# The first unit of a decoder trunk: tile 0 multiplied in plain float32, its halves made later

### What is the reference?

```python
def swiglu(x, w_in, w_out):
    gate, up = jnp.split(x @ w_in, 2, axis=-1)
    return (jax.nn.silu(gate) * up) @ w_out

for i in range(DEPTH):                                   # DEPTH = 2, D_MODEL = 1024, D_FF = 2816
    x = x + 0.5 * swiglu(rmsnorm(x, ln_ff1[i]), w_ff1_in[i], w_ff1_out[i])
    h = rmsnorm(x, ln_mix[i])
    x = x + mixer(h)                                     # i = 0: gated convolution, i = 1: windowed attention
    x = x + 0.5 * swiglu(rmsnorm(x, ln_ff2[i]), w_ff2_in[i], w_ff2_out[i])
return rmsnorm(x, ln_final)
```

### What was edited?

- Unit 0, tile 0: eight plain float32 matmuls of the gained rows (a buffer of their own, `x0g`) by the raw weights, in place of 24 of float32r halves. The hi and lo halves of tile 0's rows, which unit 1 needs, are made behind the split of unit 0.
- Unit 1's raw weights go to `raw_next`, so their load waits for nothing; unit 2's load waits for tile 0's product, too.
- The gain rows of the first norms have a semaphore and a transpose of their own; the other rows follow later.
- The warm-up is 7 matmuls on a constant tile ahead of everything, in place of 18 transposes; a Silu of one column stands ahead of ScalarE's work.
- `squares` of tile 0 is moved ahead of tile 1's hi halves, that of tile 1 behind the last pieces; counts of semaphores are shifted to fit. A memset of GpSimd moves to the convolution.

```diff
-WARM_UP = 18
+WARM_UP = 7
...
+        raw_next = scratch[:, 0:KD * W].rearrange("p (k n) -> p k n", k=KD)
+        x0g = scratch[:, 4096:5120].rearrange("p (k n) -> p k n", k=KD)
+        warm_src = scratch[:, 5120:5248]
...
             sp.dma_start(x[:, 0, :], x_in[0, 0:P, :]).then_inc(x_landed[0], 16)
-            load_in(0, 0, 0, F, (0, 1))
+            load_in(0, 0, 0, F, (0, 1), free=False, landed=first_landed)
             sp.dma_start(x[:, 1, :], x_in[0, P:2 * P, :]).then_inc(x_landed[1], 16)
-            load_in(0, 0, 0, F, (2, 3))
-            load_in(1, 0, UNIT, F + UNIT)
+            load_in(0, 0, 0, F, (2, 3), free=False, landed=first_landed)
+            load_in(1, 0, UNIT, F + UNIT, to=raw_next, free=False)
...
                     load_out(o, s, 0)
+                    if s == 0:
+                        sp.wait_ge(proj_done, 1)
...
+            def first_hi(half):
+
+                act.wait_ge(x0g_ready, half + 1)
+                ks = slice(half * HALF, (half + 1) * HALF)
+                act.activation(xT_hi[:, ks, 0:P], x0g[:, ks, :], ACT.Copy).then_inc(x0_hi_done, 1)
...
-            split_in(0, 0, (0,))
-            norm_hi(0, 0)
-            split_in(0, 0, (1, 2, 3))
+            act.wait_ge(consts_ready, 1)
+            act.activation(warm[:, :], minus_half[:, :], ACT.Silu)
+            split_in(0, 0, (0, 1))
+            squares(0, 0)
             norm_hi(0, 1)
-            squares(0, 0)
+            split_in(0, 0, (2, 3))
             squares(0, 1)
+            for half in range(2):
+                first_hi(half)
...
+            def first_gain(half):
+
+                dve.wait_ge(xT_ps, half + 1)
+                ks = slice(half * HALF, (half + 1) * HALF)
+                dve.tensor_tensor(x0g[:, ks, :], tp4[half], gain_of(0, half), ALU.mult).then_inc(x0g_ready, 1)
+
+            def first_lo(half):
+
+                dve.wait_ge(x0_hi_done, half + 1)
+                ks = slice(half * HALF, (half + 1) * HALF)
+                dve.tensor_tensor(xT_lo[:, ks, 0:P], x0g[:, ks, :], xT_hi[:, ks, 0:P].bitcast(F32),
+                                  ALU.subtract).then_inc(x0_lo_done, 1)
+
+            dve.memset(warm_src, 1.0).then_inc(warm_ready, 1)
             dve.wait_ge(cols_ps, 1)
-            dve.tensor_copy(cols[:, :], proj[1][:, 0:GAIN_ROWS + CONV_ROWS]).then_inc(cols_ready, 1)
+            dve.tensor_copy(cols[:, 0:2 * KD], proj[1][:, 0:2 * KD]).then_inc(cols_ready, 1)
             dve.wait_ge(cols_ready, 1)
-            norm_gain(0, 0)
-            split_in(0, 0, (0,))
-            norm_rest(0, 0)
-            split_in(0, 0, (1, 2, 3))
+            first_gain(0)
+            first_gain(1)
+            dve.wait_ge(cols_ps, 2)
+            dve.tensor_copy(cols[:, 2 * KD:], proj[1][:, 2 * KD:GAIN_ROWS + CONV_ROWS]).then_inc(cols_ready, 1)
+            dve.wait_ge(cols_ready, 2)
+            split_in(0, 0, (0, 1))
             norm_lo(0, 1)
+            split_in(0, 0, (2, 3))
+            for half in range(2):
+                first_lo(half)
...
+            def project_whole(ks):
+
+                for k in ks:
+                    if k % HALF == 0:
+                        pe.wait_ge(x0g_ready, k // HALF + 1)
+                    if k % 2 == 0:
+                        pe.wait_ge(first_landed[k // 2], 32)
+                    last = pe.matmul(proj[0][:, :], x0g[:, k, :], raw_in[:, k, :], start=(k == 0), stop=(k == KD - 1))
+                if KD - 1 in ks:
+                    last.then_inc(proj_done, 1)
+
+            def transpose_cols(n_rows):
+
+                pe.transpose(proj[1][:, 0:n_rows], rows[0:n_rows, :], ident[0:n_rows, 0:n_rows]).then_inc(cols_ps, 1)
+
+            pe.wait_ge(warm_ready, 1)
+            for _ in range(WARM_UP):
+                pe.matmul(acc[0][0][:, 0:P], warm_src, warm_src, start=True, stop=True)
             pe.wait_ge(ident_ready, 2)
+            pe.wait_ge(first_rows_landed, 16)
+            transpose_cols(2 * KD)
             transpose_x(0, 0)
-            pe.wait_ge(rows_landed, 16 * (len(gains) + 1))
-            n_rows = GAIN_ROWS + CONV_ROWS
-            pe.transpose(proj[1][:, 0:n_rows], rows[:, :], ident[0:n_rows, 0:n_rows]).then_inc(cols_ps, 1)
-
-
-            for _ in range(WARM_UP):
-                pe.transpose(acc[0][0][:, 0:P], ident[:, :], ident[:, :])
+            project_whole(range(0, 1))
+            pe.wait_ge(rows_landed, 16 * len(gains))
+            pe.wait_ge(cols_ready, 1)
+            transpose_cols(GAIN_ROWS + CONV_ROWS)
...
-                project(m, u, 0, u % 2, range(0, HALF), first=True)
+                if s == 0:
+                    project_whole(range(1, HALF))
+                else:
+                    project(m, u, 0, u % 2, range(0, HALF), first=True)
                 transpose_x(m, 1)
-                project(m, u, 0, u % 2, range(HALF, KD), first=True)
+                if s == 0:
+                    project_whole(range(HALF, KD))
+                else:
+                    project(m, u, 0, u % 2, range(HALF, KD), first=True)
                 project(m, u, 1, u % 2, first=True)
...
+                    if s == 0:
+                        pe.wait_ge(x0_lo_done, 2)
                     middle(1, 1, start=True)
```

More of the change, by code:

```diff
@@ L210, in build @@
         x_landed = [sem(f"x_landed{t}") for t in range(NT)]
+        first_rows_landed = sem("first_rows_landed")
         rows_landed = sem("rows_landed")
+        first_landed = [sem(f"first_landed{q}") for q in range(PIECES)]
+        warm_ready = sem("warm_ready")
+        x0g_ready = sem("x0g_ready")
+        x0_hi_done = sem("x0_hi_done")
+        x0_lo_done = sem("x0_lo_done")
         pos_landed = sem("pos_landed")
@@ L287, in _, with load_in @@
         def _(sp):
-            def load_in(u, s, col, up=None, pieces=range(PIECES)):
+            def load_in(u, s, col, up=None, pieces=range(PIECES), to=raw_in, free=True, landed=in_landed):
                 src = w_in[s].rearrange("(k p) n -> p k n", p=P)
                 for q in pieces:
-                    if not isinstance(u, int) or u >= 1:
+                    if free:
                         sp.wait_ge(in_lo_done, PIECES * (u - 1) + q + 1)
@@ L299, in load_in @@
                         for n, at in enumerate((col, up)):
-                            sp.dma_start(raw_in[:, ks, n * UNIT:(n + 1) * UNIT],
-                                         src[:, ks, bass.ds(at, UNIT)]).then_inc(in_landed[q], 16)
+                            sp.dma_start(to[:, ks, n * UNIT:(n + 1) * UNIT],
+                                         src[:, ks, bass.ds(at, UNIT)]).then_inc(landed[q], 16)
             def load_out(o, s, row):
@@ L382, in _ @@
                                pattern=[[-1, 2 * P]], channel_multiplier=1).then_inc(consts_ready, 1)
-            pool.memset(z_feat[:, :, 0:2], 0.0).then_inc(pads_ready, 1)
             def rope_sums(n):
@@ L410, in _ @@
                                        ALU.pow).then_inc(rstd_ready, 1)
+                if m < len(STAGES) and STAGES[m] == CONV:
+                    pool.memset(z_feat[:, :, 0:2], 0.0).then_inc(pads_ready, 1)
                 if m < len(STAGES) and STAGES[m] == ATTN:
@@ L417, in _, with split_in @@
         def _(act):
-            def split_in(u, slot, pieces):
+            def split_in(u, slot, pieces, raw=raw_in):
                 for q in pieces:
-                    act.wait_ge(in_landed[q], 32 * (u + 1))
+                    if isinstance(u, int) and u == 0:
+                        act.wait_ge(first_landed[q], 32)
+                    else:
+                        act.wait_ge(in_landed[q], 32 * u)
                     if q == 0 and (not isinstance(u, int) or u >= 2):
                         act.wait_ge(proj_done, 2 * (u - 1))
-                    act.activation(in_hi[:, slot, 2 * q:2 * q + 2, :], raw_in[:, 2 * q:2 * q + 2, :],
+                    act.activation(in_hi[:, slot, 2 * q:2 * q + 2, :], raw[:, 2 * q:2 * q + 2, :],
                                    ACT.Copy).then_inc(in_hi_done, 1)
@@ L447, in norm_hi @@
                 for half in range(2):
-                    act.wait_ge(gained, 4 * m + 2 * t + half + 1)
+                    act.wait_ge(gained, 4 * m + 2 * t + half - 1)
                     act.activation(xT_hi[:, half * HALF:(half + 1) * HALF, t * P:(t + 1) * P],
@@ L478, in last_hidden_hi @@
                                ACT.Copy).then_inc(hT_hi_done, 1)
+            def first_hi(half):
+                act.wait_ge(x0g_ready, half + 1)
+                ks = slice(half * HALF, (half + 1) * HALF)
+                act.activation(xT_hi[:, ks, 0:P], x0g[:, ks, :], ACT.Copy).then_inc(x0_hi_done, 1)
             for n, g in enumerate(gains):
                 act.dma_start(rows[n * 2 * KD:(n + 1) * 2 * KD, :],
-                              g.rearrange("l (k p) -> (l k) p", p=P)).then_inc(rows_landed, 16)
+                              g.rearrange("l (k p) -> (l k) p", p=P)).then_inc(rows_landed if n else first_rows_landed, 16)
```

(25 more changed lines are left out.)

### What did one profiled run look like?

How to read it: one execution, slowest core, us unless ns; L and a number is a source line. 1 busy time by engine, 2 the same in 40 slices (tenths; PEclk the granted TensorE clock), 3 DMA queues, 4 the chain that set the end, 5 groups by cost and what they waited for, 6 DMA issues and landing times.

```text
span 933.5 us, 12971 instructions
## 1 busy us (share of the span) xinstructions
PE 918.5 (98%) x4203; PEld 758.1 (81%) x4203; DVE 732.1 (78%) x1286; ACT 440.6 (47%) x615; POOL 27.2 (3%) x55
## 2 busy tenths in 40 slices
PE   7999999999999999999999999999999999999996
PEld 6788888788888888888888888888878888888885
DVE  5988888768756988888889888887676689888884
ACT  6453444456444444435365353444575463444432
POOL 1000000000000000000000000000411000000000
PEclk9999999999999999999999999999999999999999
DMA  8765665448624665656457565664350187565622
GB/s 267 231 214 191 188 217 179 153 144 291 225 96 157 209 216 179 204 179 197 149 172 246 178 196 191 188 216 136 136 180 5 47 283 230 184 219 178 200 94 70
DMA packets 122101, 168.83 MB, mean 181 GB/s; under 512 B 8588, under 2 KB 98772, under 8 KB 122068
## 3 DMA queue, kind: packets, MB, share of 16 engines
q1 hardware_dynamic: 121936, 168.35, 56.2%
q10 hardware_dynamic: 132, 0.04, 0.0%
HBM read 167.31 MB, written 1.05 MB: 180 GB/s over the span
## 4 chain that ended last, share of the span: by engine, by line
PE 87%; DVE 5%; DMA 3%; ACT 2%; issue 2%; POOL 0%; SPq 0%; DVEq 0%; POOLq 0%; ACTq 0%
PE acc L1115 28%; PE proj L1099 18%; PE proj L1101 18%; PE proj L1100 18%; DVE scratch L783 2%; DVE in_lo L711 2%; DMA raw_out<-in_w_ff_out 1%; DVE out_lo L718 1%; PE tp L1150 1%; ACT in_hi L424 1%; DMA raw_in<-in_w_ff_in 1%; PE tp L1163 1%; DMA raw_in<-in_attn_w_qkv 1%; PE proj L1291 1%; PE acc L1317 1%
## 5 line engine op out<-in xcount | busy, mean ns | idle before, releaser
L1099 PE MATMUL proj<-in_hi,xT_hi 128*128 128x512 f32 x848 | 332.2, 392 | 0.9 <-DVE gated L774 0.6
L1101 PE MATMUL proj<-in_hi,xT_lo 128*128 128x512 f32 x848 | 330.1, 389 | 0.0
L1100 PE MATMUL proj<-in_lo,xT_hi 128*128 128x512 f32 x848 | 330.0, 389 | 0.0
L711 DVE TENSOR_TENSOR in_lo<-raw_in,in_hi 128x1024 fp32r<-128x1024 f32 x212 | 251.1, 1224 | 41.5 <-ACT in_hi L424 41.0
L424 ACT ACTIVATE in_hi<-raw_in 128x1024 fp32r<-128x1024 f32 x212 | 212.8, 1050 | 16.9 <-PE proj L1101 6.0
L468 ACT ACTIVATE gated<-proj,rstd 128x256 f32<-128x256 f32 x88 | 41.7, 474 | 337.1 <-PE proj L1101 337.0
L783 DVE STREAM_TRANSPOSE scratch<-gated 32x128 f32<-32x128 f32 x640 | 193.5, 302 | 8.3
L1099 PEld LDWEIGHTS proj<-in_hi,xT_hi 128*128 128x128 f32 x848 | 159.2, 188 | 36.0 <-issue 1.3
L1101 PEld LDWEIGHTS proj<-in_hi,xT_lo 128*128 128x128 f32 x848 | 159.2, 188 | 33.1
L1100 PEld LDWEIGHTS proj<-in_lo,xT_hi 128*128 128x128 f32 x848 | 159.3, 188 | 32.4
L718 DVE TENSOR_TENSOR out_lo<-raw_out,out_hi 128x1024 fp32r<-128x1024 f32 x96 | 113.7, 1222 | 13.2 <-ACT out_hi L432 11.9
(11 more groups left out here) (105 smaller groups left out, 442.5 us busy)
## 6 DMA issues: line engine op xcount, KB each, us to landing
raw_in<-in_w_ff_in SPq DMA_DIRECT2D x352, 256.0 KB
raw_out<-in_w_ff_out SPq DMA_DIRECT2D x88, 512.0 KB, 4.2
raw_in<-in_conv_w_in SPq DMA_DIRECT2D x24, 512.0 KB
raw_in<-in_attn_w_qkv SPq DMA_DIRECT2D x12, 512.0 KB
raw_out<-in_conv_w_out SPq DMA_DIRECT2D x8, 512.0 KB, 5.5
raw_out<-in_attn_w_o SPq DMA_DIRECT2D x8, 512.0 KB, 3.7
x<-in_x SPq DMA_DIRECT2D x2, 512.0 KB, 4.8
scratch<-in_ln_final SPq DMA_DIRECT2D x1, 512.0 KB, 4.3
```

The costliest lines, as they stand in the source:

```text
L711: dve.tensor_tensor(in_lo[:, slot, 2 * q:2 * q + 2, :], raw_in[:, 2 * q:2 * q + 2, :], in_hi[:, slot, 2 * q:2 * q + 2, :].bitcast(F32), AL ...
L1099: pe.matmul(proj[t][:, :], x_hi, in_hi[:, slot, k, :], start=(k == 0), stop=False)
L1100: pe.matmul(proj[t][:, :], x_hi, in_lo[:, slot, k, :], start=False, stop=False)
L1101: last = pe.matmul(proj[t][:, :], x_lo, in_hi[:, slot, k, :], start=False, stop=(k == KD - 1))
```

### What were the times without the change?

| what | value |
|---|---|
| time, median of 3 runs | 935.6 us (935.37 to 935.81) |
| the profiled execution: time, span | 935.29 us, 933.5 us |
| PE busy | 918.5 us (98%) |
| DVE busy | 732.1 us (78%) |
| ACT busy | 440.6 us (47%) |
| chain that ended last | PE 87%, DVE 5%, DMA 3%, ACT 2%, issue 2% |

### What happened to the run time?

The edit hardly moved the run time (-0.29%).

The changed kernel takes 933.1 us, the median of 7 runs (932.61 to 934.83), against 935.81 us before on the same chip (7 runs): ratio 0.9971, 95% interval 0.9961 to 0.9981. In the experiments, again beside the kernel before on one chip, it took 931.89 us against 935.21 us, ratio 0.9964 (0.9950 to 0.9977). It is faster, by 2.7 and 3.3 us.

What follows compares the result with a forecast made beforehand. The prediction took TensorE, busy for 98% of the span, to bound the kernel, so only an earlier start of its steady flow counts. Output products 2.3 us earlier gave 935.6 - 2.3 = 933.3 us, range 932.2 to 934.6.

Steps and rivals of the forecast that it cites:

- Only the start of the flow counts, and nothing takes it back: TensorE from unit 1's products on: nearly no waits, so only an earlier start reaches the end; VectorE has slack in the loop.
- A plain product of 512 columns costs about 0.83 us: Tile 0 of unit 0 on TensorE: each of eight plain products estimated at some 0.83 us, from eight of 64 columns.
- Tile 0 ends near 14.3 us, two products behind the last piece of weights, and tile 1 near 20: TensorE in unit 0: last raw piece lands at 12.4 us, six products fit before it; tile 1 ends near 20, not 22.4.
- ScalarE and VectorE keep unit 1 back; it starts 1.9 us and the output products 2.3 us earlier: Start of unit 1: both engines still split the whole unit; VectorE's gated product ends near 21.2 us and releases unit 1.
- 17.2 us to unit 1's weights: ScalarE at the start: it reaches unit 1's weights near 17.2 us, counted on with the durations of the trace.
- The table load of 1.28 us leaves the chain: ScalarE ahead of the output products: the table load of 1.28 us no longer stands in its chain.
- The strongest way to a slower end: all of tile 0 at half rate, 939 us: Tile 0 on TensorE: gaps between pieces keep half rate, products 1.66 us each, tile 1 ends near 27 us; slower 0.05.

### Why was the prediction right, and which of its steps were off?

The prediction was 933.3 us (932.2 to 934.6), faster; the measured 933.1 us lies in the range. Two causes make the gain. The first and larger is that tile 0 of unit 0 (the first 128 rows by the first 512 columns of weights; unit 1 is the next 512), multiplied in plain float32 from the raw weights, no longer waits for split weights (ScalarE and VectorE split each float32 operand in two halves, and three products of halves stand for one plain product): with 24 halved products put back in its place, in the order of ScalarE and VectorE that goes with them, and TensorE kept busy ahead of them, the kernel took 933.95 us, the changed one on the same chip 931.89 us, so this is worth 2.06 us of 3.3 (1.5 us in the traces, by the first output product). The second is the table load for Silu, which leaves ScalarE's chain: with it put back, the stretch from ScalarE's first split of unit 1 to the first output product grew from 15.03 to 16.04 us, that is 1.0 us. This 1.0 us is read from traces; the times don't show it clearly, as the early Silu alone took the kernel before from 935.07 to 934.47 us with an interval that includes no gain, and without it the changed kernel took 932.93 us.

The changed kernel was traced twice: the first trace is of an execution of 934.83 us, the second of one of 932.11 us. The number came out partly by luck. Forecast were output products 2.3 us earlier; they were 1.20 us earlier in the first trace and 3.06 us in the second, and the median of 933.1 us lies between these two executions.

Point by point:

- *Only the start of the flow counts, and nothing takes it back.* Right in the second trace: the first output product is 3.06 us earlier and the last matmul 3.17 us. In the first trace 0.75 us of 1.20 was lost on the way, mostly in longer waits of TensorE for the other engines.
- *A plain product of 512 columns costs about 0.83 us.* The size is right, by luck. The forecast took a row of eight records of 64 columns for eight products; a plain float32 product shows as two records, and the kernel's loop makes four there, 256 columns in all. Scaled by columns it would have given 1.66 us. Measured are two passes 0.43 us apart, 0.86 us at full rate, against three halved products at 0.23 us each, 0.69 us. The change makes tile 0's arithmetic dearer; what it buys is not waiting for the splits.
- *Tile 0 ends near 14.3 us, two products behind the last piece of weights, and tile 1 near 20.* Close where the rate was full early, but for another reason: in the chain of the second trace tile 0 ends at 14.8 us and tile 1 at 20.25 us, and TensorE ran on through the last eight passes of tile 0 (11.17 us, 3.60 us long) without a wait for weights. With half rate to 10.4 us, in the first trace, tile 0 ended near 16.6 us, no earlier than the 16.4 us of before.
- *ScalarE and VectorE keep unit 1 back; it starts 1.9 us and the output products 2.3 us earlier.* The mechanism is right: in the second trace TensorE stands idle for 0.46 us at the end of tile 1, until VectorE's gated product, which frees the accumulator, is there. The size is the term that was off. Unit 1 and the output products are 2.46 and 3.06 us earlier in the second trace, 0.59 and 1.20 us in the first. Counted on for ScalarE were 17.2 us to unit 1's weights; it was 16.77 us and 18.65 us. The forecast doesn't write out the terms of its 17.2 us, so which of them was too long is not known; one way to overshoot is to add full durations, as two splits of ScalarE in a row take 1.99 us and not twice 1.06. And it took one rate of TensorE for granted.
- *The table load of 1.28 us leaves the chain.* Right, and it is worth 1.0 us there: before, VectorE paused 0.37 and 0.46 us for ScalarE there, and without the load it runs through and sets the pace itself, so the rest of the 1.28 us was slack. The Trainium skill, "ScalarE: Activation LUTs", section "What ACT_TABLE_LOAD costs", gives about 1.28 us for the load, which agrees, and about 2.66 us for a whole switch with its drain, which doesn't: before, the Silu starts 1.29 us behind the load's start.
- *The strongest way to a slower end: all of tile 0 at half rate, 939 us.* The mechanism was there and was milder, and it needed no gaps between the pieces. In the first trace TensorE was slow through two of the eight plain products, up to 10.4 us, and that execution took 934.83 us; in the second the full rate came at 6.67 us, and it took 932.11 us. I take this for what spreads the changed kernel's runs from 932.61 to 934.83 us; shown it is in these two, which have a trace. The step argued it as all or nothing for tile 0, and it came in part.

What was not told apart: the plain products and the order of ScalarE and VectorE that they allow (tile 1's halves and one of the squares ahead of the last splits). With halved products TensorE couldn't have started unit 1 before about 21.2 us (an estimate, from a first halved product at 9.28 us, 48 products of 0.23 us and 0.87 us of transposes), against 20.71 us in the second trace, so the order alone can't give all of it; how much it gives was not run. The separate buffer for unit 1's weights was not tried alone; with it, the early gain rows, the warm-up and the early Silu but halved products the first output product came at 33.32 us, and with the early Silu alone at 33.34 us, so by themselves they save nothing that shows. But TensorE reads the old buffer until 14.8 us, and so the plain products need the new one. Without the warm-up the kernel took 933.44 us, which its interval doesn't separate from the changed one. About half a microsecond of the 3.06 hangs on when the last weight piece is there: ScalarE took it at 12.44 us in the trace of before, at 11.95 us in that with the early Silu alone and at 11.93 us with the halves put back and the gap filled. That it differs between executions is likely, but the kernel before has one trace only.

### What carries over to other kernels?

At the start of a kernel a dearer product that needs only raw data can beat a cheaper one that waits for two engines to prepare it; count what each waits for, not its cost. Load a function's table before the first data lands, where ScalarE is idle anyway. And if a stage at the start moves from another engine to TensorE, TensorE's rate in those microseconds becomes part of the time: leave no gap there, and take more than one trace before judging, as the full rate came at 10.4 us in one trace of this kernel and at 6.67 us in the other.

### What did the runs show of the hardware?

- TensorE's rate at the start varies between traces of nearly the same instructions: the changed kernel twice, and once with its early Silu left out. With the first matmul at 1.04 or 1.05 us and hardly a gap, eight transposes near 4.6 us took 1.97, 1.97 and 1.10 us, and plain passes reached their 0.43 us near 10.4 us, at 6.67 us and from the beginning. The granted clock reads 1.00 for these first microseconds in all three traces, so there the distance of starts tells the rate and the column doesn't: 0.86 us a pass is half the rate of 0.43. The times at which these traces first record a clock at all, full each time, fit the distances: 10.50, 6.61 and 4.54 us. The three are not from one chip, so whether the execution or the chip makes the difference is not shown. The Trainium skill, "TensorE: Matmul & The Clock Gate", Part 1, says that the number of slow matmuls at a kernel's start varies from run to run, and the two traces of the changed kernel, with the full rate near 10.4 and at 6.67 us, agree.
- With tile 0 by halves and a gap of 2.82 us ahead of it, TensorE's granted clock fell from 1.00 to 0.50 inside the gap and the products went 0.43 us apart; the full rate was back near 15 us. With 18 transposes in that gap, which left 0.68 us of it, the clock stayed full and the products went 0.23 us apart.
